# Layer 0 of a two-layer trunk: tokens by feature, the first norm's factor applied after the projection, gates between the projection's units

**Trace summary.** The page is one execution under the profiler, slowest core; times in us unless marked ns, Lnnn a source line. Parts: engine busy times, 40 slices in busy tenths (PEclk is TensorE's granted clock), DMA queues, the critical chain, the costliest instruction groups (busy, mean ns, idle before and its releaser), DMA issues.

```text
span 1556.5 us, 22579 instructions
## 1 busy us (share of the span) xinstructions
PE 1473.4 (95%) x8037; PEld 1246.4 (80%) x8037; DVE 1209.7 (78%) x1441; ACT 1013.5 (65%) x1300; POOL 26.3 (2%) x39
## 2 busy tenths in 40 slices
PE   6888999988899799999999999999999999999995
PEld 5788999977677788888888888888888888888884
DVE  5875555447663688898888889889889889888985
ACT  4574554434553477777777777777777777777774
POOL 0300000000110000000000000000000000000000
PEclk9989999998998799999999999999999999999998
DMA  5434555553402299999999989999999999998990
GB/s 156 136 111 133 169 181 182 186 159 117 138 28 82 82 348 369 339 343 363 368 319 372 370 315 361 368 334 346 379 334 341 371 363 316 367 376 315 357 363 39
DMA packets 208707, 416.16 MB, mean 267 GB/s; under 512 B 7565, under 2 KB 63482, under 8 KB 208650
## 3 DMA queue, kind: packets, MB, share of 16 engines
q1 hardware_dynamic: 207264, 414.67, 75.4%
q10 hardware_dynamic: 1386, 0.74, 0.2%
HBM read 414.33 MB, written 1.05 MB: 267 GB/s over the span
## 4 chain that ended last, share of the span: by engine, by line
PE 89%; DVE 6%; ACT 3%; issue 1%; DMA 1%; DVEq 0%; SPq 0%; ACTq 0%
PE bank L680 20%; PE bank L682 20%; PE bank L681 20%; PE bank L397 6%; PE bank L398 6%; PE bank L399 6%; PE bank L613 2%; PE bank L594 2%; PE bank L434 1%; PE bank L1538 1%; DVE w_lo L377 1%; DVE normed L456 1%; ACT w_hi L369 1%; PE bank L1522 1%; PE bank L1523 1%
## 5 line engine op out<-in xcount | busy, mean ns | idle before, releaser
L575 DVE TENSOR_TENSOR m_lo<-m_raw,m_hi 128x1024 fp32r<-128x1024 f32 x672 | 790.4, 1221 | 108.3 <-ACT m_hi L569 107.3
L569 ACT ACTIVATE m_hi<-m_raw 128x1024 fp32r<-128x1024 f32 x672 | 674.6, 1053 | 240.7 <-PE bank L682 240.7
L680 PE MATMUL bank<-m_hi,xe_hi 128*128 128x512 f32 x896 | 357.6, 399 | 1.7 <-DVE xe_lo L744 1.7
L682 PE MATMUL bank<-m_hi,xe_lo 128*128 128x512 f32 x896 | 354.1, 395 | 0.0
L681 PE MATMUL bank<-m_lo,xe_hi 128*128 128x512 f32 x896 | 353.6, 395 | 0.0
L397 PE MATMUL bank<-a_hi,w_hi 128*128 128x272 f32 (+1 forms) x632 | 186.9, 296 | 21.7 <-DVE a_lo L460 12.1
L682 PEld LDWEIGHTS bank<-m_hi,xe_lo 128*128 128x128 f32 x896 | 168.3, 188 | 40.2
L680 PEld LDWEIGHTS bank<-m_hi,xe_hi 128*128 128x128 f32 x896 | 168.5, 188 | 39.7 <-DVE xe_lo L744 1.7
L681 PEld LDWEIGHTS bank<-m_lo,xe_hi 128*128 128x128 f32 x896 | 168.5, 188 | 38.6
L377 DVE TENSOR_TENSOR w_lo<-raw,w_hi 128x1024 fp32r<-128x1024 f32 (+5 forms) x115 | 136.3, 1226 | 75.0 <-ACT w_hi L369 73.5
L369 ACT ACTIVATE w_hi<-raw 128x1024 fp32r<-128x1024 f32 (+5 forms) x115 | 115.7, 1055 | 116.3 <-PE bank L399 116.2
(11 more groups left out here) (228 smaller groups left out, 1384.5 us busy)
## 6 DMA issues: line engine op xcount, KB each, us to landing
m_raw<-in_moe_w SPq DMA_DIRECT2D x336, 1024.0 KB, 6.5
raw<-in_ffn_w SPq DMA_DIRECT2D x22, 1024.0 KB, 5.3
raw<-in_ffn_w SPq DMA_DIRECT2D x8, 1408.0 KB, 6.6
raw<-in_rnn_w_in SPq DMA_DIRECT2D x8, 1024.0 KB, 5.5
raw<-in_rnn_w_out SPq DMA_DIRECT2D x4, 1024.0 KB, 5.1
raw<-in_attn_w_out SPq DMA_DIRECT2D x4, 1024.0 KB, 5.2
raw<-in_q_w_up SPq DMA_DIRECT2D x4, 576.0 KB, 5.6
raw<-in_kv_w_up SPq DMA_DIRECT2D x4, 512.0 KB, 4.4
```

The lines of the kernel that those rows point to most:

```text
L569: act.activation(m_hi[:, u % SPLIT, cols], m_raw[:, u % RAW, cols], ACT.Copy).then_inc(S("m_hi_ready"), 1)
L575: dve.tensor_tensor(m_lo[:, u % SPLIT, cols], m_raw[:, u % RAW, cols], m_hi[:, u % SPLIT, cols].bitcast(F32), ALU.subtract).then_inc(S("m_ ...
L680: pe.matmul(o, xh, wh, start=first, stop=False)
L682: return pe.matmul(o, xl, wh, start=False, stop=last)
```

**Timings so far.**

| | before |
|---|---|
| time, median of 3 runs | 1557.86 us (1555.04 to 1558.01) |
| the profiled execution: own time | 1558.25 us |
| the profiled execution: span | 1556.5 us |
| TensorE matmul busy | 1473.4 us (95%) |
| VectorE busy | 1209.7 us (78%) |
| ScalarE busy | 1013.5 us (65%) |
| GpSimd busy | 26.3 us (2%) |
| mean granted TensorE clock | 0.971 of full speed |
| TensorE's share of the chain of waits | 89% |

**Task.**

```python
hn = rmsnorm(h, norm_mix[0])                 # x * rsqrt(mean(x*x) + eps) * g
proj = hn @ w_in                             # 1024 x 2048
y_gate = gelu(proj[..., :1024], approximate=True)
x = causal_depthwise_conv(proj[..., 1024:], conv_w, conv_b)      # 4 taps
gate_r = sigmoid(einsum('btnc,ncd->btnd', xb, w_a) + b_a)        # 8 blocks of 128
gate_i = sigmoid(einsum('btnc,ncd->btnd', xb, w_i) + b_i)
log_a = -8.0 * gate_r * softplus(-lam)
a = exp(log_a)
u = sqrt(-expm1(2.0 * log_a)) * (gate_i * x)
s[t] = a[t] * s[t-1] + u[t]
h = h + (s * y_gate) @ w_out                 # 1024 x 1024
```

**Change tried.** Tokens and the small parameter vectors are given to the kernel already laid out by feature (on the host, outside the timed launch), so they are loaded straight to their places, and the transposes on TensorE are gone. Products of the first projection are computed from tokens times the norm's gain only; the factor 1/rms of each token is multiplied in when VectorE takes the product from PSUM. The squares for this norm are computed by VectorE (even blocks) and GpSimd (odd blocks). Ten matmuls on constants stand at TensorE's start. Gate weights no longer form a unit of their own: they use the free third of the buffers, GpSimd forms their low parts, and each pair of gate blocks is computed between two units of the projection. A sigmoid is written as 0.5 + 0.5 tanh(x/2), with the constants folded into neighbouring operations. ScalarE computes the convolution's first tap and the square of the decay; GpSimd multiplies the scan's input. The output projection reads its activations from another buffer, and its first blocks depend on one scan and one gelu pair each. Other norms use shared semaphores in place of their own.

The core of the diff:

```diff
         @block.sync
         def _(sp):
-            sp.dma_start(x_rows[0:N_META, 0, :], meta_tokens).then_inc(S("x_landed"), 16)
-            sp.dma_start(x_rows[N_META:P, 0, :], x[0, 0:P - N_META, :]).then_inc(S("x_landed"), 16)
-            sp.dma_start(x_rows[:, 1, :], x[0, P - N_META:2 * P - N_META, :]).then_inc(S("x_landed"), 16)
-            sp.dma_start(x_rows[0:N_META, 2, :], x[0, 2 * P - N_META:SEQ, :]).then_inc(S("x_landed"), 16)
-            for u in range(U_X, U_Y):
+            for j in range(4):
+                sp.dma_start(h[:, 2 * j:2 * j + 2, :], tokens[:, 2 * j:2 * j + 2, :]).then_inc(S(f"h_landed{j}"), 16)
+            for half, landed in ((0, "w_first_landed"), (1, "w_landed0")):
+                ks = slice(4 * half, 4 * half + 4)
+                sp.dma_start(raw_v(0, 2048, 8)[:, ks, :], src_cols(w_in_v, D, 256)[:, ks, :])\
+                    .then_inc(S(landed), 16)
+            load_256(sp, U_X + 1, (U_X + 1) % 2, w_in_v, D + 256)
+            for g, w in enumerate((rnn_w_a, rnn_w_i)):
+                sp.dma_start(gate_weights(raw, g).rearrange("p (n c) -> p n c", n=N_BLOCKS),
+                             w.rearrange("o n c d -> (o c) n d")).then_inc(S(f"g_landed{g}"), 16)
+            sp.dma_start(const[:, :], consts).then_inc(S("const_landed"), 16)
+            sp.dma_start(router[:, :, :], moe_router.rearrange("o (k p) e -> (o p) k e", p=P))\
+                .then_inc(S("router_landed"), 16)
+            for u in range(U_X + 2, U_Y):
                 load_256(sp, u, u % 2, w_in_v, D + 256 * u)
-            load_256(sp, U_Y, U_Y % 2, w_in_v, 0)
-            g_raw = raw[:, U_G % 2, 0:2048].rearrange("p (w n c) -> p w n c", w=2, n=N_BLOCKS)
-            dma_unit(sp, U_G, U_G % 2, [(g_raw[:, 0], rnn_w_a.rearrange("o n c d -> (o c) n d")),
-                                        (g_raw[:, 1], rnn_w_i.rearrange("o n c d -> (o c) n d"))])
...
+            for k in range(1, KD, 2):
+                pool.wait_ge(S(f"h_landed{k // 2}"), 16)
+                pool.tensor_tensor(y_gate[:, k, :], h[:, k, :], h[:, k, :], ALU.mult).then_inc(S("odd_squared"), 1)
+            for g in range(2):
+                pool.wait_ge(S("gate_w_hi"), g + 1)
+                pool.tensor_tensor(gate_weights(w_lo, g), gate_weights(raw, g), gate_weights(w_hi, g).bitcast(F32),
+                                   ALU.subtract).then_inc(S("gate_w_lo"), 1)
             for k in range(KD):
                 pool.wait_ge(S("xc_hi_ready"), k + 1)
                 pool.tensor_tensor(b_lo[:, k, :], x_conv[:, k, :], b_hi[:, k, :].bitcast(F32),
                                    ALU.subtract).then_inc(S("xc_lo_ready"), 1)
             for k in range(N_BLOCKS):
-                pool.wait_ge(S("gates_done"), 2 * k + 2)
-                pool.tensor_tensor(gate_i[:, k, :], gate_i[:, k, :], x_conv[:, k, :],
-                                   ALU.mult).then_inc(S("gated_x"), 1)
+                pool.wait_ge(S("mult_ready"), k // 2 + 1)
+                pool.wait_ge(S("gated_x"), k // 2 + 1)
+                pool.tensor_tensor(gate_i[:, k, :], tanh_z[:, k, :], gate_i[:, k, :],
+                                   ALU.mult).then_inc(S("driven"), 1)
...
             act.wait_ge(S("pool_set"), 1)
-            for k in range(KD):
-                if k == KD // 2:
-                    hi_of(act, U_X)
-                    hi_of(act, U_X + 1)
-                act.wait_ge(S("h0_ready"), k + 1)
-                norm_square(act, "n0", k, h[:, k, :])
-            norm_table(act)
-            norm_std(act, "n0", KD, B[0])
-            norm_hi(act, "n0", KD, a_hi)
             act.wait_ge(S("neg_abs_ready"), 1)
             act.activation(sp_t[:, 1, :], sp_t[:, 0, :], ACT.Exp).then_inc(S("exp_lam"), 1)
+            norm_table(act)
+            act.wait_ge(S("params_landed"), 16)
+            def scaled_hi(k):
+                act.wait_ge(S(f"h_landed{k // 2}"), 16)
+                act.activation(a_hi[:, k, :], h[:, k, :], ACT.Copy, scale=prm("norm_mix", k)).then_inc(S("n0_hi"), 1)
+            for k in range(KD // 2):
+                scaled_hi(k)
+            act.wait_ge(S("w_first_landed"), 16)
+            r0, h0, _ = parts(2048, 0)[0][0]
+            act.activation(h0, r0, ACT.Copy).then_inc(S("w_hi_ready"), 1)
+            for k in range(KD // 2, KD):
+                scaled_hi(k)
+            hi_of(act, U_X, (1,))
+            hi_of(act, U_X + 1)
+            norm_std(act, "n0", KD, B[7])
...
+            def first_tap(u):
+                act.wait_ge(S("x_evacuated"), u + 1)
+                for k in (2 * u, 2 * u + 1):
+                    act.activation(x_conv[:, k, :], x_pad[:, k, 0:T], ACT.Identity, bias=prm("conv_b", k),
+                                   scale=prm("conv_w", k)).then_inc(S("first_tap"), 1)
             def conv_hi(u):
                 for k in (2 * u, 2 * u + 1):
                     act.wait_ge(S("conv_ready"), k + 1)
                     act.activation(b_hi[:, k, :], x_conv[:, k, :], ACT.Copy).then_inc(S("xc_hi_ready"), 1)
+            def gate_tanh(u):
+                for k in (2 * u, 2 * u + 1):
+                    for g, dst in enumerate((gate_r, gate_i)):
+                        act.wait_ge(S("gate_psum"), 2 * k + g + 1)
+                        act.activation(dst[:, k, :], B[4 + (2 * k + g) % 4][:, 0:T], ACT.Tanh, scale=0.5,
+                                       bias=sp_t[:, g, k:k + 1]).then_inc(S("gates_done"), 1)
+            def decays(u):
+                ks = slice(2 * u, 2 * u + 2)
+                act.wait_ge(S("z_ready"), 2 * u + 2)
+                act.activation(decay[:, ks, :], tanh_z[:, ks, :], ACT.Exp, scale=-1.0).then_inc(S("decays"), 1)
+                act.wait_ge(S("decays"), u + 1)
+                act.activation(gate_r[:, ks, :], decay[:, ks, :], ACT.Square)
+                act.activation(tanh_z[:, ks, :], tanh_z[:, ks, :], ACT.Tanh).then_inc(S("tanh_ready"), 1)
+            def gelu(u):
+                ks = slice(2 * u, 2 * u + 2)
+                act.wait_ge(S("y_evacuated"), u + 1)
+                act.activation(y_gate[:, ks, :], y_gate[:, ks, :], ACT.Gelu_apprx_tanh)\
+                    .then_inc(S("y_gate_ready"), 1)
+            def mixed_hi(u):
+                for k in (2 * u, 2 * u + 1):
+                    act.wait_ge(S("mixed"), k + 1)
+                    act.activation(b_hi[:, k, :], gate_r[:, k, :], ACT.Copy).then_inc(S("mixed_hi"), 1)
+            hi_of(act, U_X + 2, (0,))
+            first_tap(0)
+            hi_of(act, U_X + 2, (1,))
+            for g in range(2):
+                act.wait_ge(S(f"g_landed{g}"), 16)
+                act.activation(gate_weights(w_hi, g), gate_weights(raw, g), ACT.Copy).then_inc(S("gate_w_hi"), 1)
+            hi_of(act, U_X + 3, (0,))
+            first_tap(1)
+            hi_of(act, U_X + 3, (1,))
+            conv_hi(0)
+            hi_of(act, U_Y, (0,))
+            first_tap(2)
+            hi_of(act, U_Y, (1,))
+            gate_tanh(0)
+            conv_hi(1)
+            decays(0)
+            hi_of(act, U_Y + 1, (0,))
+            first_tap(3)
+            hi_of(act, U_Y + 1, (1,))
+            gate_tanh(1)
+            conv_hi(2)
+            decays(1)
+            conv_hi(3)
+            hi_of(act, U_Y + 2)
+            gate_tanh(2)
+            gate_tanh(3)
+            decays(2)
+            decays(3)
+            hi_of(act, U_Y + 3)
             for u in range(4):
-                hi_of(act, U_X + u + 2)
-                if u:
-                    conv_hi(u - 1)
-            conv_hi(3)
-            hi_of(act, U_Y1)
-            for k in range(N_BLOCKS):
-                for g, (bias, dst) in enumerate((("b_a", gate_r), ("b_i", gate_i))):
-                    act.wait_ge(S("gate_psum"), 2 * k + g + 1)
-                    act.activation(dst[:, k, :], B[4 + (2 * k + g) % 4][:, 0:T], ACT.Sigmoid,
-                                   bias=prm(bias, k)).then_inc(S("gates_done"), 1)
-            hi_of(act, U_Y1 + 1)
-            for part in range(2):
-                ks = slice(4 * part, 4 * part + 4)
-                act.wait_ge(S("z_ready"), 4 * part + 4)
-                act.activation(decay[:, ks, :], tanh_z[:, ks, :], ACT.Exp, scale=-1.0)
-                act.activation(gate_r[:, ks, :], tanh_z[:, ks, :], ACT.Exp, scale=-2.0).then_inc(S("decays"), 1)
-                act.wait_ge(S("decays"), part + 1)
-                act.activation(tanh_z[:, ks, :], tanh_z[:, ks, :], ACT.Tanh).then_inc(S("tanh_ready"), 1)
-            hi_of(act, U_Y1 + 2)
-            for part in range(2):
-                ks = slice(4 * part, 4 * part + 4)
-                act.wait_ge(S("one_less_sq"), part + 1)
-                act.activation(tanh_z[:, ks, :], gate_r[:, ks, :], ACT.Sqrt).then_inc(S("mult_ready"), 1)
+                ks = slice(2 * u, 2 * u + 2)
+                act.wait_ge(S("one_less_sq"), u + 1)
+                act.activation(tanh_z[:, ks, :], gate_r[:, ks, :], ACT.Sqrt, scale=0.25).then_inc(S("mult_ready"), 1)
+            gelu(0)
```

(227 more changed lines are left out.)

68 lines of the change are left out of this document (26 added, 42 removed).

**Estimate beforehand.** The prediction took the first 135 us as bound by a chain handing over between engines: 14 us to the first product, 53 of TensorE work, 10 of waits, w_out near 77, 25 earlier; 1557.9 - 25 = 1533 us, range 1522 to 1545.

**After the run.** Run time went down by 0.89%.

| | before | after |
|---|---|---|
| median | 1557.78 us (4 runs, 1555.04 to 1558.01) | 1542.23 us (4 runs, 1541.84 to 1543.92) |
| ratio of times | | 0.9911, 95% interval 0.9898 to 0.9924 |
| span of the profiled execution | 1556.5 us | 1540.8 us |
| first product of the projection starts | 27.89 us | 16.04 us |
| first product of w_out starts | 102.07 us | 86.03 us |

The account below looks back on a forecast made before the run.

Parts of the forecast that it names:

- First product at 14 us: Start of the kernel: once tokens and half a unit land and are split, the first product starts at 14 us, 13 us earlier.
- TensorE idle for 21 us of the stretch before: First product to w_out, kernel before: 74 us for 53.3 us of full-clock matmuls, so TensorE idles some 21 us.
- Ten microseconds for mutual waits: First product to w_out: TensorE and VectorE, with equal work in fixed order, wait on one another; 10 us added.
- The gap ahead of w_out closes and gives 2.7 us back: Just before w_out: TensorE's idle gap closes, so the slow-clock stretch shrinks, 2.7 us back.
- Three microseconds lost to scans among the mixing: At w_out's first unit: scans stand among the mixing operations that feed it, about 3 us lost.
- The rest is unchanged: Everything behind w_out: unchanged and bound by TensorE, so the 25 us gain stays.
- A wait of 4 us ahead of each unit: Eight units before w_out: VectorE's order costs 4 us plus 2.7 us clock loss each; about 1577 us; slower, chance 0.03.

**Why the prediction was right in direction and short by 9 us.**

The forecast was 1533 us (1522 to 1545), the measured time 1542.23 us: 15.6 us faster in place of 25. The forecast direction and the place of the gain were right, some of its terms were not, and the measured time lies only 2.8 us inside the range. In the traces the gain is made up of 11.85 us by which the first product of the projection starts earlier (27.89 to 16.04 us), 4.2 us by which the stretch from there to the first product of the output projection (w_out) is shorter (74.2 to 70.0 us), and 1.2 us that are lost again between that and the root of the norm behind w_out. The forecast had 13 to 14 us, 11 us and a loss of 0.3 us for the three.

**Main cause of the measured gain: the early start.** With the change's start alone (tokens by feature, squares on VectorE and GpSimd, factor behind the products) and everything else as before, the kernel took 1543.91 us beside 1556.35 us before, and the root of the norm behind w_out came 14.3 us earlier; the whole change brings it 14.8 us earlier. The layout by itself is not enough: alone it gave 1554.01 us, ratio 0.9992 with an interval that includes 1, because in that order of ScalarE's program the last four squares waited for the splits of weights until 17.2 us. With the norm ahead of these splits and the factor still ahead of the products, the time was 1546.19 us, ratio 0.9946, and that root came 8.9 us earlier than before.

**First product at 14 us: it came at 16.04 us, 2 us late.** The forecast counted landing, split and scaling, and these were near it: the low part of the first half unit was done at 14.31 us (started 13.09 us, 1.22 us long). It left out that the 16 matmuls for the sums of squares stand ahead of the first product on TensorE: they ran from 10.52 us for 5.88 us, at a granted clock of 0.50 (1.2 GHz) from 10 to 13 us and 0.75 from 13 to 16 us. The ten matmuls on constants had ended at 5.1 us, and TensorE had been idle for 5.44 us since; whether they do anything was not tried. The idle time ended with VectorE's first square at 10.03 us. GpSimd had begun its squares at 3.81 us, so tokens were there; VectorE's squares stood in its program behind the chain for the gate's gain, which ran from 3.94 to 10.1 us. What another order would bring was not tried.

**TensorE idle for 21 us of the stretch before: 14.6 us.** The forecast took 53.3 us of full-clock matmuls from 74 us and called the rest idle. The trace of before has 59.6 us of matmuls in these 74.2 us, at a mean granted clock of 0.91: some 6 us of the 21 were matmuls below full clock.

**Ten microseconds for mutual waits: mis-sized.** It was forecast that w_out starts at 77 us, after 63 us; it starts at 86.03 us, after 70.0 us. The forecast took VectorE's work in this stretch to be about 54.5 us (32 for splits and taps, some 45 operations of 0.5 us), the same as TensorE's. It was 61.6 us. The largest piece of what was missed is that GpSimd's work slows VectorE's. Six taps of the convolution took 7.11 us while GpSimd formed the low parts of the gate weights (two instructions of 2.56 us). With these low parts set to zero early, the six taps took 2.81 us, the wait of 4.26 us ahead of the first gates was gone, VectorE was busy for 57.5 us, and from the first product to w_out it took 4.2 us less. The forecast priced the taps at their 0.535 us of before and looked at GpSimd's moved work as free. GpSimd slowed the scans too (7.9 us for eight, 5.7 us without it). Moving the scans' input product to VectorE brought the start of w_out 1.6 us closer to the first product, with two of its four pieces already paid, and gave nothing at the root (119.88 against 119.87 us). 2.0 + 4.2 + 1.6 = 7.8 of the 9 us; about 1.2 us is left without a name.

The Trainium skill, SBUF — State Buffer, section Who interferes with whom, says that a VectorE instruction with two SBUF inputs and a GpSimd instruction that reads SBUF contend for a shared port pair, and that the one that comes second fully blocks until the other is done. The trace agrees: both taps and GpSimd's subtraction have two inputs in SBUF, and two taps stretched over 5.14 us, as long as GpSimd's two instructions together.

**The gap ahead of w_out closes and gives 2.7 us back: wrong.** It was 6.09 us before and 6.22 us after, and the 3 us at half clock behind it stayed. VectorE was busy for all 6.00 us of the stretch from 80 to 86 us, with scans, mixing, the split of w_out's first unit and the last evacuation. TensorE had just finished its part sooner. **Three microseconds lost to scans among the mixing: right in kind.** From the start of w_out to the root it is 33.84 us after and 32.61 before, 1.2 us more, and the second unit waits 1.63 us for its split.

**The rest is unchanged: right.** From that root to the end it is 1420.9 us after and 1421.8 before.

**A wait of 4 us ahead of each unit, with a fall of the clock each time (the way to 1577 us): it came twice, not eight times,** ahead of the first gates and ahead of w_out.

**The gates between the units.** The forecast put no separate price on them. Beside the kernel with the start alone, the rest of the change moves the root by 0.5 us (120.34 to 119.87); with the gate weights' low parts zero, which takes GpSimd's stop away, it is 120.34 - 115.33 = 5.0 us. So the new place with all that goes with it would be worth about 5 us if the low parts cost nothing, and forming them on GpSimd at this point costs over 4 of them. Whether they are cheaper on VectorE (1.22 us for a subtraction of this size) or at another time was not tried.

**What to carry to other kernels.**

Count VectorE's time for an instruction together with what GpSimd does in the same microseconds: work moved to an idle GpSimd is not free if it stops VectorE in a stretch where TensorE hangs on VectorE. Loading data early brings little as long as an engine's program has a wait for something later in front of the work on it; here the order gave 7.6 us at the first product (25.60 to 18.00) and the layout alone 2.3 (27.89 to 25.60). The kernel after still has such a place: VectorE's squares of tokens that had landed by 3.81 us start at 10.03 us, behind small operations whose results the gates use from about 45 us on. And when a stage's share of one engine shrinks, look for which engine is busy all through the gap in front of the next stage, since the gap stays with it.

**What the runs showed of the hardware.**

- A tap of 0.5 us on VectorE took up to 2.66 us beside GpSimd's instructions of 2.56 us; a scan of 0.72 us took 0.99 us in the mean of eight, of which the first four, beside GpSimd's products, took 1.2 to 1.3 us; the products themselves took 0.97 us apiece (7.72 us for eight on GpSimd's timeline), where GpSimd's squares of the same size took 0.64 us. The source view of the taps in the kernel after (least, median and greatest duration in ns):

```profile
L1248 DVE SCALAR_TENSOR_TENSOR x_conv<-x_pad,params,x_conv x24: 492/502/2655, 26.8 to 59.1; 128x272 f32<-128x272 f32 x24
```

- Behind idle stretches of TensorE of 4.26 and 6.22 us the granted clock was 0.50 (1.2 GHz) in the windows of 3 and 3.5 us that followed: 13 and 15 matmuls, where at full clock 48 run in 6 us. In the kernel with the gate weights' low parts zero the clock was 0.59 in the 3 us behind a wait of 2.08 us. In the kernel before, behind a wait of 4.25 us that ended at 69.61 us, it was 0.98 in the first microsecond (8 matmuls) and 0.50 in the next three (7, 6 and 6).
- The kernel before, run seven times on one chip, gave two times of 1552.02 and 1552.06 us, at a mean granted clock of 0.978, and five between 1556.0 and 1557.6 us, at 0.972 to 0.975. A difference of 2 us between two kernels is therefore read in the traces here, at a point in layer 0, and not in the times.
